# A hybrid decoder trunk on one core: the producers of five TensorE waits moved

## The chip, the cores and the metric

The kernel runs on one core of a Trainium2 chip. The metric is the device time of one execution in microseconds; the kernel before takes 1164.44 us (median of three runs, 1163.22 to 1168.73). The engines are TensorE (PE, with PEld for its weight loads), VectorE (DVE), ScalarE (ACT), GpSimd (POOL) and SyncE (SP), which issues most transfers.

## The reference

512 tokens of width 1024 pass two layers, one even and one odd, and a last RMSNorm. In short:

```python
def _rmsnorm(x, g):
    return x * rsqrt(mean(square(x), -1) + EPS) * g

for i in range(2):
    h = _rmsnorm(x, norm_g)
    z = h @ w_in                       # one combined input projection, with a SiLU gate
    if i % 2 == 0:                     # HGRN2 (8 heads) and RWKV-7 (16 heads)
        y = concat([_rmsnorm(_hgrn2(qa, fa, ia, lb), hg_norm), _rwkv7(rb, kb, vb, wlr, alr, ...)])
    else:                              # MoBA attention (8 heads) and RG-LRU (8 blocks)
        y = concat([_moba(qc, kc, vc), _rglru(xd, conv_w, ...)])
    x = x + (y * silu(gate)) @ w_out
    x = x + (p[i] @ ple_proj[i]) * sigmoid(_rmsnorm(x, ple_norm[i]) @ ple_gate[i])
return _rmsnorm(x, final_norm)
```

## The kernel before

Everything is held transposed, features on the 128 partitions and the 512 tokens along the row, so that the width of 1024 is eight chunks. Every large product is computed in three parts: an f32 operand is split into a high half (rounded to the fast format fp32r) and a low half (what is left), and `split_products` issues high by high, high by low and low by high. The weights lie in 290 units of four 128x128 blocks in the order in which TensorE uses them; SyncE loads a unit into one of four slots, GpSimd splits it (`split_unit`, L357 to L366), and TensorE frees the slot (`units_done`). The high half of an activation is made on ScalarE, its low half on VectorE or GpSimd. The order of each engine's work is written out by hand, and semaphores alone tie the engines together. TensorE's work is one straight stream per layer:

- The begin (even round 0, L838 to L850). The first tile is projected from raw chunks, before the norm is known; between them products with a matrix of ones add up the squares (`first_sums`). ScalarE makes highs and squares, VectorE the lows (`raw_lows`). The root of the sum then scales what was projected raw.
- Eight even rounds (0 to 7), each with eight tiles, among which the small products of both head kinds of this round and the one before are laid. In round 0 there is no round before; its value transposes (`hg_values`, L762) wait for VectorE's first masked copy (`masked`, L1987 by way of a helper).
- The last round (L956) has one tile left and fills up with the products of the per-layer embedding (`embed_tile`, L523) and the first steps of the output projection (`out_steps`, L1033). A step is one output block n and one quarter q of the 16 input chunks; `OUT_STEPS` gives their order, 32 steps for 8 outputs and 4 quarters.
- The gate projection, then four odd rounds (`odd_round`, L1190). The first one too is projected raw in its first four tiles; the chunks are normed and split anew (`odd_high` on ScalarE, `odd_low` on VectorE) for the fifth. `mo_values` (L1112) transposes the values, which VectorE scales (`odd_scaled`, L2488), and `mo_transposes` (L1137) the softmax weights, which VectorE normalises.

VectorE's part of the first odd round stands at L2595 to L2602:

```python
odd_scaled(2, mk)
for c in range(5):
    odd_low(c)
attend(i, 0)
attend(i, 1)
odd_scaled(3, mv)
for c in range(5, KC):
    odd_low(c)
```

## Time and profile before

| | |
|---|---|
| median of three runs | 1164.44 us (1163.22 to 1168.73) |
| the profiled execution | 1168.88 us |
| its span, first to last instruction | 1167.1 us |
| TensorE busy | 1135.8 us (97%) |
| VectorE / GpSimd / ScalarE busy | 795.5 / 671.0 / 460.0 us |
| mean granted TensorE clock | 0.998 of full |
| chain of waits that ended last | TensorE 87%, VectorE 6%, issue 2%, ScalarE 1% |

Busy time is the union of an engine's instructions. Matmuls overlap in the records and their ends are modelled, so the starts of two products that follow each other tell their pace better than their lengths do. An f32 product is two records of a product in the timeline. "issue" is time in which an engine waited for nothing that the profile shows.

### The profile page before, as it was taken

The numbers are of one execution on the slowest core, as the hardware profiler recorded it, in microseconds if no ns is written. First come the engines' busy times: TensorE is split into PE (matmuls) and PEld (weight loads), VectorE is DVE, ScalarE is ACT, GpSimd is POOL, SyncE is SP. The second block draws the span as 40 slices with busy tenths as digits, with TensorE's granted clock in tenths as the row PEclk, the third lists the DMA queues.
The fourth block names the chain that finished last, engine by engine and source line by source line (L and its number), as shares of the span: only waits on it lengthen the run. The fifth ranks groups of instructions, "written<-read, shape, count | busy, mean of one in ns | idle before, by whom it ended". The sixth has DMA issues, their size and how long they took to land.

```text
span 1167.1 us, 31046 instructions
## 1 busy us (share of the span) xinstructions
PE 1135.8 (97%) x12076; PEld 907.8 (78%) x12076; DVE 795.5 (68%) x1348; ACT 460.0 (39%) x873; POOL 671.0 (57%) x618
## 2 busy tenths in 40 slices
PE   7999999999999999999999999999999999999996
PEld 4788878887888878878887778887677777778884
DVE  7884784775857847857667441639968686867637
ACT  5553353433523533435246310226244434352224
POOL 6762552642635625536346567877747575749872
PEclk9999999999999999999999999999999999999999
DMA  6221221221211212212112143332322232223331
GB/s 201 83 70 45 64 67 38 59 65 39 66 57 47 76 39 64 58 39 66 57 47 73 49 145 117 92 98 90 100 64 90 64 90 63 91 62 100 99 90 72
DMA packets 46891, 87.39 MB, mean 75 GB/s; under 512 B 5824, under 2 KB 7104, under 8 KB 46656
## 3 DMA queue, kind: packets, MB, share of 16 engines
q1 hardware_dynamic: 44496, 81.04, 23.8%
q10 hardware_dynamic: 2288, 4.72, 1.2%
q8 instruction: 91, 1.49, 0.5%
q14 instruction: 16, 0.13, 0.0%
HBM read 83.65 MB, written 2.10 MB: 73 GB/s over the span
## 4 chain that ended last, share of the span: by engine, by line
PE 87%; DVE 6%; issue 2%; ACT 1%; DVEq 0%
PE psum L442 84%; PE psum L1145 1%; DVE h_split L2486 1%; PE psum L604 1%; DVE y L1878 1%; DVE mix L1878 1%; DVE h_split L1878 1%; DVE mix L2665 0%; DVE psum L2422 0%; PE psum L766 0%; PE psum L602 0%; DVE mix L2430 0%; ACT mix L1274 0%; DVE mix L2661 0%; DVE psum L2437 0%
## 5 line engine op out<-in xcount | busy, mean ns | idle before, releaser
L442 PE MATMUL psum<-h_split,w_hi 128*128 128x512 f32 x2320 | 743.5, 401 | 12.7 <-DVE h_split L1878 8.6
L442 PEld LDWEIGHTS psum<-h_split,w_hi 128*128 128x128 f32 x2320 | 422.0, 188 | 110.7 <-issue 25.1
L442 PE MATMUL psum<-h_split,w_lo 128*128 128x512 f32 x1160 | 454.1, 391 | 0.0
L363 POOL TENSOR_SCALAR w_hi<-w_raw 128x512 fp32r<-128x512 f32 x290 | 215.8, 744 | 405.0 <-PE psum L442 265.3
L365 POOL TENSOR_TENSOR w_lo<-w_raw,w_hi 128x512 fp32r<-128x512 f32 x290 | 414.1, 1428 | 24.2
L442 PEld LDWEIGHTS psum<-mix 64*64 64x64 f32 (+3 forms) x8256 | 229.9, 138 | 69.7 <-issue 50.9
L1274 ACT ACTIVATE mix<-psum 128x512 f32<-128x512 f32 (+4 forms) x289 | 138.9, 494 | 366.6 <-PE psum L442 216.3
L442 PE MATMUL psum<-mix 64*64 64x64 f32 (+5 forms) x8256 | 270.7, 236 | 4.9 <-issue 4.2
L442 PEld LDWEIGHTS psum<-h_split,w_lo 128*128 128x128 f32 x1160 | 218.0, 188 | 48.0 <-issue 0.7
L1274 ACT ACTIVATE mix<-mix 128x512 f32<-128x512 f32 (+3 forms) x258 | 132.7, 548 | 108.4 <-DVE mix L2403 49.1
L1987 DVE COPY_PREDICATED mix<-mask,psum 128x128 f32<-128x128 uint8 (+1 forms) x192 | 81.8, 470 | 46.5 <-PE psum L442 42.7
L1274 ACT ACTIVATE mix<-psum,mix 128x512 f32<-128x512 f32 (+3 forms) x88 | 53.3, 630 | 91.9 <-PE psum L442 62.9
L1878 DVE SCALAR_TENSOR_TENSOR mix<-mix 128x512 f32<-128x512 f32 (+1 forms) x112 | 86.2, 775 | 3.2
L1878 DVE SCALAR_TENSOR_TENSOR mix<-psum,mix 128x64 f32<-128x64 f32 (+1 forms) x80 | 37.4, 468 | 47.5 <-ACT mix L1274 38.3
L2136 DVE COPY mix<-psum 128x128 f32<-128x128 f32 (+1 forms) x80 | 25.4, 317 | 56.0 <-PE psum L442 55.3
L1274 ACT ACTIVATE h_split<-y 128x512 fp32r<-128x512 f32 x41 | 24.3, 628 | 74.6 <-PE psum L442 74.2
L2022 DVE TENSOR_TENSOR mix<-mix 128x256 f32<-128x256 f32 x56 | 35.0, 624 | 0.1
L2025 DVE TENSOR_TENSOR mix<-mix 128x256 f32<-128x256 f32 x56 | 35.0, 626 | 0.0
L2026 DVE TENSOR_TENSOR mix<-mix 128x256 f32<-128x256 f32 (+6 forms) x56 | 29.4, 525 | 0.0
L2403 DVE TENSOR_TENSOR mix<-mix,psum 128x512 f32<-128x512 f32 x16 | 10.9, 680 | 24.8 <-PE psum L442 24.8
L2330 DVE TENSOR_TENSOR h_split<-y,h_split 128x512 fp32r<-128x512 f32 x10 | 11.5, 1206 | 23.4 <-ACT h_split L1274 23.4
L1882 DVE TENSOR_TENSOR h_split<-mix,h_split 128x512 fp32r<-128x512 f32 x16 | 18.6, 1162 | 12.3 <-ACT h_split L1274 12.3
(150 smaller groups left out, 773.2 us busy)
## 6 DMA issues: line engine op xcount, KB each, us to landing
w_raw<-wall SPq DMA_DIRECT2D x290, 256.0 KB, 2.6
mix<-xT SPq DMA_DIRECT2D x4, 512.0 KB, 6.9
mix<-xT ACTq DMA_DIRECT2D x1, 2048.0 KB, 8.1
out<-mix SPq DMA_DIRECT2D x7, 256.0 KB, 2.5
mix<-pT ACTq DMA_DIRECT2D x2, 512.0 KB, 3.6
mix<-lru_w ACTq DMA_DIRECT2D x4, 256.0 KB, 3.2
mix<-w2a ACTq DMA_DIRECT2D x16, 32.0 KB, 2.2
mask<-mask_u SPq DMA_DIRECT2D x1, 432.0 KB, 7.3
```

Of the source, the lines that this page charges most:

```text
L363: pool.tensor_scalar(w_hi[:, slot, :, :], w_raw[:, slot, :], 1.0, 0.0, ALU.mult, ALU.add).then_inc(sem["w_hi"], 1)
L365: pool.tensor_tensor(w_lo[:, slot, :, :], w_raw[:, slot, :], w_hi[:, slot, :, :].bitcast(F32).rearrange("p k n -> p (k n)"), ALU.subtract) ...
L442: return pe.matmul(o, lhsT, rhs, start=start, stop=stop, skip_group_check=True)
L604: last = pe.transpose(o[:, at], (b_t if n == 1 else k_t)[:, at], ident)
L1274: return act.activation(o, i, func, bias=bias, scale=scale, **kw)
L1878: return dve.scalar_tensor_tensor(out=o, in0=a, scalar=scalar, in1=b, op0=op0, op1=op1)
L1882: dve.tensor_tensor(h_split[:, KC + c, :], hn[:, c % 2, :], h_split[:, c, :].bitcast(F32), ALU.subtract).then_inc(sem["h_ready"], 1)
L1987: return dve.copy_predicated(dst, mask, src)
L2022: dve.tensor_tensor(q_dst, q_src, t_even.to_broadcast([P, nb, m]), ALU.mult)
L2025: dve.tensor_tensor(k_dst, k_src, t_odd.to_broadcast([P, nb, m]), ALU.mult)
L2026: dve.tensor_tensor(tot[lvl].rearrange("p (b m) -> p b m", m=1), t_even, t_odd, ALU.mult).then_inc(sem["hg_lvl"], 1)
L2136: dve.tensor_copy(dst, src).then_inc(sem["rw_pb"], 1)
```

## The change

Five places change.

1. At the begin TensorE multiplies a block of zeros three times before it waits for the first chunk. The zeros and a block of ones are set first on VectorE, and this block (`centre`) takes the place of the loaded ones in `first_sums`. The sums of squares stand earlier between the chunks, the last two ahead of the second tile instead of inside it, and the wait for the loaded constants comes behind all of them. VectorE adds up squares before it prepares constants.
2. In round 0 VectorE makes the first masked copy ahead of level 3.
3. In the last round ScalarE splits the embedding ahead of the table load and the key scale.
4. The step (output 0, quarter 1) moves from the ninth place to the sixth. ScalarE's overwriting of the first quarter waits for one step more, and TensorE asks for split inputs at each step of output 0.
5. In the first odd round GpSimd makes the low halves of chunks 2, 3, 6 and 7, before and after the first split of unit group `g_odd`; VectorE makes 0, 1, 4, then the scaled values, then the two masked maxima, then 5.

TensorE's begin in the order before; `h_split,w_hi` and `h_split,w_lo` are a chunk's three products, `mix,fconst` is a product of squares with the loaded ones:

```order
L442 MATMUL psum<-h_split,w_hi 128x512 [waits raw_ready]
L442 MATMUL psum<-h_split,w_hi 128x512
L442 MATMUL psum<-h_split,w_lo 128x512
L442 MATMUL psum<-mix,fconst 128x512 [waits sq_ready,const_loaded]
L442 MATMUL psum<-h_split,w_hi 128x512 [waits raw_ready,w_ready]
```

These rows stand at the fourth and fifth chunk. The begin of the program now, where the products of zeros and of squares both read `mix` alone:

```order
L460 MATMUL psum<-mix 128x512 [waits preset]
L460 MATMUL psum<-mix 128x512 x2
L460 MATMUL psum<-h_split,w_hi 128x512 [waits raw_ready,w_ready]
L460 MATMUL psum<-h_split,w_hi 128x512
L460 MATMUL psum<-h_split,w_lo 128x512
L460 MATMUL psum<-h_split,w_hi 128x512 [waits raw_ready]
L460 MATMUL psum<-h_split,w_hi 128x512
L460 MATMUL psum<-h_split,w_lo 128x512
L460 MATMUL psum<-mix 128x512 [waits sq_ready]
L460 MATMUL psum<-h_split,w_hi 128x512 [waits raw_ready,w_ready]
```

The first product of squares moved from behind the fourth chunk to behind the second, and `const_loaded` is no longer among its waits.

VectorE in the first odd round before, from the scaled keys on (`waits units_done`) through low halves (`hi_ready`) and masked maxima (`mo_s`, `mo_mask`, `mo_max`) to the first normalisation:

```order
L2491 TENSOR_TENSOR mix<-psum,mix 128x512 [waits units_done]
L2486 TENSOR_TENSOR h_split<-y,h_split 128x512 [waits hi_ready] x5
L1987 COPY_PREDICATED psum<-mask8,fconst 128x128 [waits mo_s]
L2512 TENSOR_REDUCE mix<-psum 128x1 [waits mo_mask]
L2514 TENSOR_SCALAR mix<-mix 128x1 [waits mo_max]
L1987 COPY_PREDICATED psum<-mask8,fconst 128x128 [waits mo_s]
L2512 TENSOR_REDUCE mix<-psum 128x1 [waits mo_mask]
L2514 TENSOR_SCALAR mix<-mix 128x1 [waits mo_max]
L2491 TENSOR_TENSOR mix<-psum,mix 128x512 [waits units_done]
L2486 TENSOR_TENSOR h_split<-y,h_split 128x512 [waits hi_ready] x3
L2519 RECIPROCAL mix<-mix 128x1 [waits mo_exp]
```

The same place on VectorE now:

```order
L2515 TENSOR_TENSOR mix<-psum,mix 128x512 [waits units_done]
L2510 TENSOR_TENSOR h_split<-y,h_split 128x512 [waits hi_ready] x3
L2515 TENSOR_TENSOR mix<-psum,mix 128x512 [waits units_done]
L2011 COPY_PREDICATED psum<-mask8,fconst 128x128 [waits mo_s]
L2536 TENSOR_REDUCE mix<-psum 128x1 [waits mo_mask]
L2538 TENSOR_SCALAR mix<-mix 128x1 [waits mo_max]
L2011 COPY_PREDICATED psum<-mask8,fconst 128x128 [waits mo_s]
L2536 TENSOR_REDUCE mix<-psum 128x1 [waits mo_mask]
L2538 TENSOR_SCALAR mix<-mix 128x1 [waits mo_max]
L2510 TENSOR_TENSOR h_split<-y,h_split 128x512 [waits hi_ready]
L2543 RECIPROCAL mix<-mix 128x1 [waits mo_exp]
```

Four low halves are gone from it, and the second scaling (the values) stands ahead of the maxima. They are on GpSimd now, between splits of weights, in code that no loop holds:

```order
L433 TENSOR_TENSOR h_split<-y,h_split 128x512 [waits hi_ready] x2
L364 TENSOR_SCALAR w_hi<-w_raw 128x512 [waits raw_loaded0,units_done]
L366 TENSOR_TENSOR w_lo<-w_raw,w_hi 128x512 [waits w_hi]
L433 TENSOR_TENSOR h_split<-y,h_split 128x512 [waits hi_ready] x2
L364 TENSOR_SCALAR w_hi<-w_raw 128x512 [waits raw_loaded1,units_done]
```

One unit is split between the two pairs; the next units of this group follow behind the second pair.

The diff, cut to its core:

```diff
-OUT_STEPS = tuple((n, 0) for n in OUT_EARLY) + tuple((n, q) for q in (1, 2, 3) for n in range(KC))
+OUT_STEPS = (tuple((n, 0) for n in OUT_EARLY[:5]) + ((0, 1),) + tuple((n, 0) for n in OUT_EARLY[5:])
+             + tuple((n, 1) for n in range(1, KC)) + tuple((n, q) for q in (2, 3) for n in range(KC)))
...
+            def odd_low(c):
+                pool.wait_ge(sem["hi_ready"], count("hi_ready", 2, c))
+                pool.tensor_tensor(h_split[:, KC + c, :], y[:, KC + c, :], h_split[:, c, :].bitcast(F32),
+                                   ALU.subtract).then_inc(sem["sum_lo"], 1)
+            g_odd = (U_ODD + 10) // SLOTS
...
+            odd_low(2)
+            odd_low(3)
+            split_unit(g_odd, 0)
+            odd_low(6)
+            odd_low(7)
...
-                last = mm(R1[:, :], ones, first_sq[c], c == 0, c == 6)
+                last = mm(R1[:, :], centre, first_sq[c], c == 0, c == 6)
...
-                    t(3, 0, 4)
-                    pe.wait_ge(const_loaded, 64)
+                    pe.wait_ge(sem["preset"], count("preset", 0, 3))
+                    for n in range(3):
+                        mm(R0[:, :], attn[:, 0:P], attn)
+                    t(3, 0, 2)
                     first_sums(0)
-                    t(3, 4, 6)
+                    t(3, 2, 4)
                     first_sums(1)
-                    t(3, 6, 7)
+                    t(3, 4, 5)
                     first_sums(2)
-                    t(3, 7, KC)
+                    t(3, 5, KC)
                     first_sums(3)
-                    t(0, 0, 1)
                     first_sums(4)
                     first_sums(6)
-                    t(0, 1, 4)
+                    pe.wait_ge(const_loaded, 64)
+                    t(0, 0, 4)
...
-                    act.wait_ge(sem["units_done"], U_OUT0 + KC)
+                    act.wait_ge(sem["units_done"], U_OUT0 + KC + 1)
...
+                split_embedding(0)
                 act.preload_act_table_set("natural_log_exp_and_others")
                 key_scale(r)
-                split_embedding(0)
...
                     level(i, 2)
+                    masked(i, 0)
                     level(i, 3)
-                    masked(i, 0)
...
                     odd_scaled(2, mk)
-                    for c in range(5):
-                        odd_low(c)
+                    odd_low(0)
+                    odd_low(1)
+                    odd_low(4)
+                    odd_scaled(3, mv)
                     attend(i, 0)
                     attend(i, 1)
-                    odd_scaled(3, mv)
-                    for c in range(5, KC):
-                        odd_low(c)
+                    odd_low(5)
```

## Rows read from the trace of the kernel before

**Rows 1.** The page: the span, TensorE's busy time, its clock in 40 slices.
```profile
span 1167.1 us, 31046 instructions
PE 1135.8 (97%) x12076; PEld 907.8 (78%) x12076; DVE 795.5 (68%) x1348; ACT 460.0 (39%) x873; POOL 671.0 (57%) x618
...
PEclk9999999999999999999999999999999999999999
```

**Rows 2.** TensorE's waits: waiting line, released by, us in total, times, longest us.
```profile
PE psum L442 <- DVE h_split L1878: 8.6, 3, 7.9
PE psum L442 <- issue: 7.5, 8, 1.5
```

**Rows 3.** Timeline, VectorE and TensorE, begin: start us, us, instructions, [idle before].
```profile
1.07 0.48 DVE L1902 MEMSET mix<- 128x512 f32 x1
...
9.31 1.05 PE L442 MATMUL psum<-h_split,w_hi 128*128 128x512 f32 x2
...
12.33 0.73 PE L442 MATMUL psum<-h_split,w_hi 128*128 128x512 f32 x2 [0.50 <-DVE h_split L1878]
...
13.31 1.12 PE L442 MATMUL psum<-mix,fconst 128*128 128x512 f32 x2
...
15.65 1.02 PE L442 MATMUL psum<-mix,fconst 128*128 128x512 f32 x2
...
17.20 1.02 PE L442 MATMUL psum<-mix,fconst 128*128 128x512 f32 x2
...
22.73 0.62 PE L442 MATMUL psum<-h_split,w_hi 128*128 128x512 f32 x2
...
23.42 0.62 PE L442 MATMUL psum<-h_split,w_hi 128*128 128x512 f32 x2
```

**Rows 4.** Timeline, TensorE and VectorE, round 0.
```profile
46.96 0.40 PE L442 MATMUL psum<-h_split,w_lo 128*128 128x512 f32 x1
48.35 0.63 PE L766 MATMUL psum<-fconst,mix 128*128 128x128 f32 x4 [0.99 <-DVE mix L1987]
...
46.65 0.43 DVE L2022 TENSOR_TENSOR mix<-mix 128x256 f32<-128x256 f32 x1
...
47.47 1.60 DVE L1987 COPY_PREDICATED mix<-mask,psum 128x256 f32<-128x256 uint8 x2
```

**Rows 5.** Timeline of the last round, all engines; the last line is the page's DMA issues.
```profile
622.53 0.37 ACTq L1575 DMA_DIRECT2D mix<-pT  x1
...
624.78 1.28 ACT L1581 ACT_TABLE_LOAD   x1
...
627.37 1.14 ACT L1274 ACTIVATE h_split<-mix 128x512 fp32r<-128x512 f32 x2
...
628.07 3.25 POOL L374 TENSOR_TENSOR h_split<-mix,h_split 128x512 fp32r<-128x512 f32 x2 [3.24 <-ACT h_split L1274]
...
629.87 1.02 PE L442 MATMUL psum<-mix,fconst 128*128 128x512 f32 x2
...
632.19 0.61 PE L442 MATMUL psum<-h_split,w_hi 128*128 128x512 f32 x2
...
mix<-pT ACTq DMA_DIRECT2D x2, 512.0 KB, 3.6
```

**Rows 6.** Timeline, TensorE, output steps.
```profile
681.72 0.40 PE L442 MATMUL psum<-h_split,w_lo 128*128 128x512 f32 x1
...
683.70 0.62 PE L442 MATMUL psum<-h_split,w_hi 128*128 128x512 f32 x2
```

**Rows 7.** Timeline, TensorE and VectorE, first odd round.
```profile
840.03 0.39 PE L442 MATMUL psum<-h_split,w_lo 128*128 128x512 f32 x1
841.33 0.63 PE L1117 MATMUL psum<-fconst,mix 128*128 128x128 f32 x4 [0.91 <-DVE mix L2491]
...
844.53 0.33 PE L1145 MATMUL psum<-fconst,mix 128*128 128x128 f32 x1 [1.23 <-DVE mix L2521]
...
831.46 6.60 DVE L2486 TENSOR_TENSOR h_split<-y,h_split 128x512 fp32r<-128x512 f32 x5
```

More of the change, by code:

```diff
@@ L428, in _ @@
                 output_low(c)
-            with pool.Fori(g_prj + 1, N_UNITS // SLOTS) as g:
+            def odd_low(c):
[3 more added lines that the diff above has]
+            g_odd = (U_ODD + 10) // SLOTS
+            with pool.Fori(g_prj + 1, g_odd) as g:
+                for slot in range(SLOTS):
+                    split_unit(g, slot)
+            odd_low(2)
[3 more added lines that the diff above has]
+            odd_low(7)
+            for slot in range(1, SLOTS):
+                split_unit(g_odd, slot)
+            with pool.Fori(g_odd + 1, N_UNITS // SLOTS) as g:
                 for slot in range(SLOTS):
@@ L459, in half_tile @@
                     if stage is not None:
-                        pe.wait_ge(sem["h_ready"], count("h_ready", stage, c))
+                        if c % 4 < 2:
+                            pe.wait_ge(sem["h_ready"], count("h_ready", stage, 4 * (c // 4) + 2 * (c % 4) + 1))
+                        else:
+                            pe.wait_ge(sem["sum_lo"], count("sum_lo", EV_ROUNDS, c - 2 * (c // 4 + 1)))
                     last = split_products(o, slot, k, h_split[:, c, :], h_split[:, KC + c, :], c == 0, c == KC - 1)
@@ L1047, in out_steps @@
                     c = 4 * q + k
-                    if at % KC == 0:
+                    if n == 0:
                         pe.wait_ge(sem["y_split"], count("y_split", 0, c))
@@ L1895, in split_embedding @@
                                       ALU.subtract).then_inc(sem["p_ready"], 1)
+            dve.memset(attn, 0.0)
+            dve.memset(centre, 1.0)
             for n, v in enumerate((EPS, LN_EPS, 20 * LN2, 1.0, -20 * LN2)):
@@ L1900, in _ @@
                     ins.then_inc(sem["preset"], 1)
-            dve.memset(attn, 0.0)
             dve.memset(psum[:, 4:6, :], 0.0)
@@ L1978, in _ @@
             first_sums(4)
+            first_sums(6)
             constants()
-            first_sums(6)
             lower_bounds()
@@ L2485, in odd_low @@
                 dve.wait_ge(sem["hi_ready"], count("hi_ready", 2, c))
-                dve.tensor_tensor(h_split[:, KC + c, :], y[:, KC + c, :], h_split[:, c, :].bitcast(F32), ALU.subtract).then_inc(sem["h_ready"], 1)
+                dve.tensor_tensor(h_split[:, KC + c, :], y[:, KC + c, :], h_split[:, c, :].bitcast(F32), ALU.subtract).then_inc(sem["h_ready"], 2)
             def odd_scaled(j, dst):
```

## The prediction, made before the changed kernel was run

> **What bounds the kernel now.** I read the page first: TensorE is busy for 1135.8 of a span of 1167.1 us [rows 1], so whatever the change brings must come out of the 31 us in which it stands. Next TensorE's list of waits. It names 17 stalls over 0.15 us, 20.6 us in all, in seven lines: the two largest stand in [rows 2], four are the single stalls on VectorE taken up below, and one is 0.6 us on ScalarE. The largest single one is the first 7.9 us, before the first data. "issue" is eight stalls of 7.5 us together. None lies behind 844.5 us: from there on TensorE never waits that long, so time won earlier is kept to the end. Then the timeline around each stall, on TensorE and on the engine that ends it. The rest of the 31 us is the tail behind the last product, which the change leaves alone.
>
> So the sum goes stall by stall on TensorE. Two prices serve everywhere. A chunk of a tile is three products, a triple: 23.42 − 22.73 = 0.69 us, 0.23 each. A product of squares in plain f32 with the triple behind it takes 17.20 − 15.65 = 1.55, so it alone costs 0.86 [rows 3].
>
> **The begin.** The fourth chunk of the first tile starts at 12.33, when VectorE hands over its low half. From there to the third chunk of the second tile (22.73) are 10.40 us. In them lie seven triples and six products of squares: 7 × 0.69 + 6 × 0.86 = 9.99. The last 0.41 are the pickup after the stall at 12.33 and the wait for the constants ahead of the first sum at 13.31. After the change one product of squares lies ahead of 12.33. It fits: chunks one and two take 1.4 us from 7.90, the squares 0.86, the third chunk 0.7, and some 1.5 us of that stretch remain idle. From 12.33 there are then seven triples, five products of squares and no constants to wait for, with one pickup of 0.1 to 0.2: 9.3 us. Gain 1.1 us. Moving the constants behind the sums on VectorE costs TensorE nothing as long as the second tile's weights and the root come later than that, which they do by microseconds.
>
> The zero products: three f32 products are six passes of twice 0.43 us at the low clock, 5.1 us together by the spacing of two products in the first chunks (1.05 for two against 0.62 later, [rows 3]). They start when VectorE's first memsets are through (the large one among them ends at 1.55 today, [rows 3]), which I put at 2 us, and end about 7, before 7.90. They let chunks one and two run at 0.69 instead of 1.3 to 1.4, 1.3 us in all. But the fourth chunk still cannot begin before 12.33: without them the same work would end at 12.4. So of the 1.1 they carry 0.1, and the order of the squares carries 1.0. The Trainium skill (TensorE: Matmul & The Clock Gate, section "What's actually happening") says that the throttled clock is the default and that activity releases it, by how busy the engine has recently been. By that rule the two pauses behind the zero products might bring the low clock back; the trace speaks against it: pauses of up to 1.5 us [rows 2] left the granted clock at its full level of 2.4 GHz, nine tenths or more in every slice [rows 1] (that it was low before 11 us is read from the spacing alone). The sum would be 1.0 by the rule and 1.1 by the row. Bounds for the begin: 0.7 (a square late at one place) and 1.3.
>
> **Round 0.** Its value transposes start at 48.35; the product before them starts at 46.96 and lasts 0.23, so 1.16 us are lost. They wait for the first masked copy (47.47, two copies in 1.60), which stands behind three operations of level 3 that start at 46.65 [rows 4]. In the new order the copy takes the place at 46.6 and ends at 47.3 to 47.4, and TensorE goes on at about 47.45. Gain 0.9 (1.16 less what is left of the wait and its pickup). What is late next is level 3, by 0.7 us, but TensorE has six more triples of 0.69 to run before it asks for that. Bounds 0.5 and 1.1.
>
> **Last round, embedding.** TensorE starts its last f32 product at 629.87; 1.55 later, at 631.42, one triple should be through. The second triple starts at 632.19, so 0.77 is lost [rows 5]. The wait is called "issue", but GpSimd's two low halves end at 628.07 + 3.25 = 631.32, and those are what it asks for. Now ScalarE makes the high halves before the table load of 624.78. It then has to stand for the embedding itself: issued at 622.53, 3.6 us to landing, so until 626.15. The two copies (1.14) end at about 627.3 instead of 628.5, GpSimd's lows about 630.0. TensorE no longer waits there: gain 0.77. The price is on ScalarE: all that is queued behind (table load, key scale, exponentials, two logarithms) comes 1.4 + 1.14 = 2.5 us later at first, and 1.4 later once the two copies no longer stand in their old place. TensorE asks for the first logarithm 1.4 us after the wait that goes, and for the second another 1.4 later. By my reckoning both have some 0.3 us to spare, so this term is the least safe: upper end 0.8, lower end −0.8 (the gain gone and as much again waited for keys). I take 0.75.
>
> **Output steps.** The product at 681.72 ends its triple at 681.95; the second triple of the next step should start 0.69 later, at 682.64, and starts at 683.70 [rows 6]: 1.06 lost to the normalised last pair. Now a step for output 0's second quarter stands there. Its inputs are the chunks 4 to 7, which are split some microseconds before, and its 2.7 us (four triples) are longer than the wait. Gain 1.05, bounds 0.8 and 1.1. The step is only moved, so no work is added; ScalarE may overwrite the first quarter one step later, with seven steps of 2.7 us still in hand.
>
> **Odd layer, first round.** The value transposes could start at 840.03 + 0.23 = 840.26 and start at 841.33: 1.07 lost. The first transpose of the weights then waits 1.2 more, until 844.53 [rows 7]. Both wait for VectorE, which has five low halves (6.60 us), two masked maxima, the scaled values, three more lows and two normalisations in that order. With four lows on GpSimd and the values scaled ahead of the maxima, VectorE has the values at about 836 and the first weights at about 841.5. TensorE reaches the first transpose at 841.9 to 842.0. Gain 2.3. GpSimd's part: a low half costs it 1.3 to 1.63 (3.25 for two, rows 5). Two from 834.8 on end at 837.4 to 838.1, asked for at 838.8 and 839.5. One split of weights (2.3 to 2.7) and two more lows end at 842.3 to 844.0, asked for at 842.8 and 843.5. So between nothing and 0.5 us is given back there. Later splits run late by the four lows, 5 to 6.5 us, but the units they make are asked for more than that later. Bounds 1.2 and 2.4.
>
> A rule speaks against that part. The Trainium skill (SBUF — State Buffer, section "Who interferes with whom") says that a VectorE instruction with two SBUF inputs contends with a GpSimd instruction that reads SBUF, and that whoever comes second waits. The five lows at 1.32 us each [rows 7] agree. It is the third rival below.
>
> **The sum.** 1.1 + 0.9 + 0.75 + 1.05 + 2.3 = 6.1 us. The profiled execution took 1168.88 (a span of 1167.1 and 1.8 around it), so it would take 1162.8. It stands 4.4 us above the median of the runs; the five waits hang on the program, not on the execution, so I take the 6.1 off the median: 1164.44 − 6.1 = 1158.3, which is 0.52% less. A measurement of this kernel tells about 0.5%, 5.8 us, from no change, so the forecast lies on that edge.
>
> **Rivals.**
> First, the last round stays the bound: the embedding lands later than 626.15 or ScalarE's delay reaches the keys, and the 0.75 turns into about −0.2. Against it stand the 3.6 us of two such transfers. Sum 5.1, time 1159.3.
> Second, the begin or round 0 does not carry: VectorE is busy without a pause ahead of 48 us, so TensorE's 1.1 may turn into a longer wait there. For it speaks that the masked copy ends a VectorE queue; against it that this queue itself starts on tiles that TensorE finishes. Sum 5.0, time 1159.4.
> Third, VectorE and GpSimd hold each other in the odd layer by the rule named: the lows 1.63 each, the last low 0.5 late and VectorE's one low 0.4 late. The odd layer gives 1.4, the sum is 5.2, time 1159.2.
> Fourth, slower: the stalls called "issue". Seven of them (without the one at 631.42) make 7.0 us, up to 1.5 each, in stretches of small products; I read them as code that is not there yet. The change puts twelve more instructions (three f32 products of two passes, with their loads) ahead of everything, so every later boundary of code moves. Should two such stalls of 1.3 fall into each of seven even rounds, they cost 18.2 instead of 7.0: 11.2 − 6.1 = 5.1 slower, 1169.5. It decides from 13.1 us of such stalls on. For it speaks that some rounds have two and some none; against it that a shift of twelve is as likely to remove as to add.
>
> **How the numbers follow.** The forecast itself 0.50 with a range of its own of 1156.3 to 1160.3 (what "issue" and the repeats may add either way); the first rival 0.13, the second 0.12, the third 0.18, the fourth 0.05, several of the first three together 0.02. Lowest: all upper bounds (6.7) and some 3 us of "issue" less, 1154.8. Highest: all lower bounds (1.0 + 0.5 less 0.8, 0.8, 1.2, that is about 2.4), 1162.0. Faster by over 0.5% (below 1158.6): a good half of the forecast, 0.30, and two fifths of the rivals on its side, 0.17: 0.47. Slower by over 0.5%: 0.04, within the fourth. The rest, 0.49, is no change that can be told.
>
> **What would show it.** Right: no stall of TensorE at the five places; the third chunk of the second tile at about 21.6; the transposes of round 0 some 2 us earlier than before; the first weight transpose of the odd layer about 6 earlier. Wrong: a new TensorE wait in the last round between 632 and 641, one on GpSimd's lows at about 843 less the shift, a longer wait before round 0's transposes, or an "issue" line well away from 7 us.

## The result, and the profile after

Twenty runs of each kernel: the kernel before takes 1166.79 us in the median, the changed one 1163.14, a ratio of 0.9962 (95% interval 0.9949 to 0.9975). A second measurement on another chip gave 0.9943 (0.9927 to 0.9960). The change makes the kernel faster by about half a per cent. The forecast of 1158.3 was wrong, and 1163.14 lies outside its range, whose upper end was 1162.0. Two things add up: the three runs that stood for the kernel before (1164.44) lie 2.3 us under its median of twenty, and the gain was 3.7 us (4.3 by the means) where 6.1 was forecast. The second measurement has a gain of 5.8 (6.3 by the means), close to the forecast, in six runs of the changed kernel, so a part of the shortfall in the first may be chance.

The page of the changed kernel, as in [rows 1]:

```profile
span 1162.1 us, 31054 instructions
PE 1139.9 (98%) x12082; PEld 910.1 (78%) x12082; DVE 794.0 (68%) x1345; ACT 460.1 (40%) x873; POOL 674.8 (58%) x622
PEclk9999999999999999999999999999999999999998
```

The profiled execution took 1163.92, 4.96 less than that of before. TensorE is busy 4.1 us longer; the three products of zeros alone make 4.6. Its waits (columns as in [rows 2]):

```profile
PE psum L460 <- issue: 6.8, 5, 2.1
PE psum L460 <- DVE h_split L1901: 2.1, 3, 1.5
PE psum L460 <- DVE bias L1923: 1.7, 1, 1.7
PE psum L787 <- ACT mix L1297: 0.6, 1, 0.6
PE psum L460 <- ACT mix L1297: 0.6, 2, 0.3
```

Behind the begin, four waits are gone (the embedding's, the output step's and the odd layer's two); of round 0's, 0.57 us are left, now on ScalarE. At the begin a wait of 0.41 for a low half remains, now ahead of the third chunk (10.66), where 0.50 stood ahead of the fourth before (12.33). "issue" is as large as before in its sum (6.8 against 7.5), but its longest has grown from 1.5 to 2.1. That stall, in the timeline of TensorE:

```profile
167.75 2.44 PE L460 MATMUL psum<-mix 64*64 64x64 f32 x117
172.32 0.97 PE L460 MATMUL psum<-mix 64*64 64x128 f32 x11 [2.13 <-issue]
173.22 1.22 PE L460 MATMUL psum<-h_split,w_hi 128*128 128x512 f32 x2
174.23 0.63 PE L460 MATMUL psum<-h_split,w_lo 128*128 128x512 f32 x1
177.12 0.66 PE L625 MATMUL psum<-fconst,mix 128*128 128x128 f32 x4
```

The same place before:

```profile
169.74 2.65 PE L442 MATMUL psum<-mix 64*64 64x64 f32 x123
173.89 0.44 PE L442 MATMUL psum<-mix 64*64 64x128 f32 x5 [1.50 <-issue]
174.26 0.73 PE L442 MATMUL psum<-h_split,w_hi 128*128 128x512 f32 x2
174.82 0.40 PE L442 MATMUL psum<-h_split,w_lo 128*128 128x512 f32 x1
176.94 0.65 PE L604 MATMUL psum<-fconst,mix 128*128 128x128 f32 x4
```

The stall comes after 117 small products of this run instead of 123: six products, 12 instructions, earlier, which is what the three zero products added. And behind it the large products take 1.22 and 0.63 where they took 0.73 and 0.40. The table of stretches gives the reason (busy time, granted clock, DMA share, GB/s):

```profile
165.80:172.30 6.50, 4.39 (x160) 1.00 0.28 83
172.50:175.90 3.40, 3.40 (x17) 0.50 0.02 5
175.90:180.00 4.10, 4.10 (x111) 1.00 0.02 4
```

For 3.4 us behind the long stall the granted clock is at its lower level, 0.50 of full, which is 1.2 GHz. From the stall's end to the transposes at 177.12 pass 4.80 us, 3.05 before, for six more small products: the fall costs some 1.4 us beside the 0.6 of the longer stall. So the lead of 2.1 us that the kernel had at round 0 (46.23 against 48.35) is −0.2 at 177.

By the same starts the lead moves further to −1.5 at 414 (among others by a stall of 0.41 that is new and one of 1.67 instead of 1.05), grows with the embedding to −0.7 at 641, to +3.6 at the value transposes of the odd layer (837.70 against 841.33: the output step, the first of the odd layer's two waits, and two stalls "issue" of 1.11 and 0.51 near 666 that this execution does not have), and to +5.0 at the first transpose of the weights.

Each of the 20 runs has its own mean clock. Eight at 0.997 or 0.998 took 1159.0 on the mean, five at 0.996 took 1163.2, and seven from 0.993 to 0.995 took 1165.6. A fall of 3.4 us lowers this mean by 0.0015. It is a rough count of the falls, as the low clock behind the last product, 4.6 to 7.9 us of it in the traces, moves the mean as much. One fall costs some 1.4 us, so the 4.1 between the first two groups must hold something else too, longer stalls for instance; the shares are open. That the first group lies near the forecast of 1158.3 is luck: the forecast started from a baseline 2.3 too low, and from 1166.79 these runs have gained 7.7, not 6.1.

### The profile page after: what moved, and what is told of

It is laid out like the page before. It is cut to its first block, busy times and chain, and to the rows that moved or that the text cites. A ratio compares the mean times of both kernels' runs of the same rounds, so it can differ in the third digit from the quotient of the medians.

```text
span 1162.1 us, 31054 instructions
## 1 busy us (share of the span) xinstructions
PE 1139.9 (98%) x12082; PEld 910.1 (78%) x12082; DVE 794.0 (68%) x1345; ACT 460.1 (40%) x873; POOL 674.8 (58%) x622
## 4 chain that ended last, share of the span: by engine, by line
PE 90%; DVE 4%; issue 2%; ACT 1%; DVEq 0%
PE psum L460 87%; PE psum L1168 1%; PE psum L625 1%; DVE h_split L1901 1%; DVE mix L2689 0%; DVE psum L2446 0%; PE psum L787 0%; PE psum L623 0%; DVE mix L2454 0%; DVE mix L2685 0%; DVE psum L2461 0%; PE psum L823 0%; ACT mix L1297 0%; DVE mix L1901 0%; DVE h_split L1917 0%
## 5 line engine op out<-in xcount | busy, mean ns | idle before, releaser
L460 PEld LDWEIGHTS psum<-mix 64*64 64x64 f32 (+2 forms) x8274 | 234.4, 138 | 77.6 <-issue 56.0
L460 PE MATMUL psum<-mix 64*64 64x64 f32 (+4 forms) x8274 | 281.9, 237 | 9.1 <-issue 6.8
L2545 DVE TENSOR_SCALAR mix<-mix 128x128 f32<-128x128 f32 (+3 forms) x32 | 26.0, 811 | 1.1
```

Of the source, the lines that this page charges most:

```text
L460: return pe.matmul(o, lhsT, rhs, start=start, stop=stop, skip_group_check=True)
L2545: dve.tensor_scalar(prob[:, n % 2, 0:w], prob[:, n % 2, 0:w], m_stat[:, 2, n:n + 1], None, ALU.mult).then_inc(sem["mo_p"], 1)
```

## Where the stalls stand

The stalls called "issue" are read here as waits for the engine's own program, which a DMA queue brings in pieces while it runs. Counting each product as two instructions (weight load and product) and each wait of TensorE's sequencer as one, every stall called "issue" but one, in both kernels, starts at position 192 to 194 in a period of 256: products 1851, 3615, 5501 and 7266 in both, whatever the work there is. The exception is the one at 631.42 before, which the prediction gave to GpSimd. The Trainium skill (Advanced Engine Details and Errata, section "ISA Cache") gives a cache line of 256 instructions; the trace agrees. The list of DMA queues (packets, MB, share of 16 engines) has a queue for them:

```profile
q8 instruction: 91, 1.49, 0.5%
```

That is 16 KB a packet, and TensorE goes on 1.3 to 1.4 us after the end of one, in all twelve of these stalls but one (1.6). The Trainium skill (Runtime: NRT & Kernel Launch, section "Instruction fetch mechanics") says that such fetches are hidden because instructions are dispatched more slowly than they come. Here they are not: 123 products of 64 by 64 and their loads last 2.65 us, and a packet takes 0.9 to 1.7 us with 1.3 to 1.4 behind it, 2.2 to 3.1 together even where it starts at once.

## The experiments

Theory A: the five moves give their 6 us in every execution; stalls for code and the falls of the clock behind the longest take part of it back, and more in the changed kernel than before. The rivals stand in each expectation. Ratios are to the kernel before on the same chip, with 95% intervals. The kernel before had medians from 1166.76 to 1168.84 in the five groups of runs, and two groups on one chip differ by 2 us, so the times of kernels from different groups are compared with that in mind.

**The kernel before, once more.**

> The kernel before, unchanged, to see the granted clock of each of its runs. Theory A (the five gains of 6.1 us are there in every execution of the changed kernel, but falls of the granted clock inside the program, some 1.7 us each, take part of them back in many executions, and they are new): nearly all runs of before show a mean clock of 0.998, that is no fall, and a median of 1166 to 1167 us. Rival B (before has such falls as often as the changed kernel, so they cancel, and one of the five gains is smaller in most executions): clocks from 0.993 to 0.998 as in the changed kernel, the slower runs at the lower clocks.

1168.82 us, ratio 0.9991 (0.9979 to 1.0003): no different, as it must be, and the chips differ by 2 us. Theory A's clause that its clock hardly falls failed: six of 12 runs stood at 0.996 and one at 0.995, and the profiled one had a stall of 1.77 at 174.62 with a fall of 3.4 us behind it. Over all 111 runs of before in these experiments, 11 stood at 0.995 or lower and 28 at 0.996. Of 26 of the changed kernel it was eight and eight.

**Without the zero products.**

```diff
-                    for n in range(3):
-                        mm(R0[:, :], attn[:, 0:P], attn)
```

> The changed kernel without the three products of zeros: 12 instructions of TensorE less, so that every later boundary of its code lies where it lay before. Theory A: the order of the squares keeps its 1.0 us, the zeros were worth 0.1; the stalls called issue go back to the places of before (about 7 us in all, none over 1.6), falls of the clock become rare and the median is 1159 to 1161 us. Rival B: 0 to 0.3 us slower than the changed kernel, 1163 to 1164, with the same spread. Rival C (the zeros matter by themselves, because they bring the clock up 6 us earlier): the first tile runs at the low clock up to 11 us, and the median is 1.5 us above the changed kernel, 1164 to 1165.

1161.01, 0.9932 (0.9913 to 0.9951): no slower than the changed kernel, although round 0 starts at 47.80 instead of 46.23. It is lower than the first measurement (0.9962) and not to be told from the second (0.9943). There is no fall in the profiled run, although one of its stalls, 1.81, is longer than theory A allowed; the stalls make 5.9. The time is theory A's, but the begin is as rival C has it: without zeros the first square runs at the low clock by its spacing (the table of stretches reads 1.00 there all the same); this square and the triple behind it take 2.99 us (10.29 to 13.28) instead of 1.55, and the third chunk of the second tile starts at 22.67 instead of 21.05, no earlier than before (22.73):

```profile
10.29 1.91 PE L460 MATMUL psum<-mix 128*128 128x512 f32 x2
11.21 1.84 PE L460 MATMUL psum<-h_split,w_hi 128*128 128x512 f32 x2
13.28 0.85 PE L460 MATMUL psum<-h_split,w_hi 128*128 128x512 f32 x2
```

**A triple between the small products.** In `even_round`:

```diff
                     state_sums(r, True)
+                    t(4, 2, 3)
                     output_sums(r, True)
```

and every later piece of tiles 4 and 5 begins one chunk further on.

> The changed kernel with one triple of large products put between the small ones of each even round (chunk 2 of tile 4 ahead of the output sums, each later triple of tiles 4 and 5 one place earlier). A block of 256 instructions in that stretch then lasts 0.7 us longer. Theory A: each of the stalls called issue in the small products (2.1, 1.0, 1.7 and 1.6 us in the profiled execution) becomes 0.5 to 0.7 shorter, the clock falls rarely, and the median is 3 to 5 us below the changed kernel, 1158 to 1160. Rival B: only the stalls shrink, 2 us, and the spread of the clocks stays. Rival D (the triple is missed where it stood): new waits on VectorE or ScalarE between the last levels or ahead of level 2, 0 to 3 us slower than the changed kernel.

1165.17, 0.9980 (0.9962 to 0.9997). It came as rival D has it: the stall behind 170 us is gone, but seven new waits of 0.32 on VectorE stand where the triple is missed, and one stall of 1.94 with a fall remains.

**Other positions of the code.** Tiny products ahead of the first chunk move all later code. One zero product and 38 tiny ones, then three zeros and 36, three zeros and 18:

```diff
                     for n in range(3):
                         mm(R0[:, :], attn[:, 0:P], attn)
+                    for n in range(36):
+                        mm(R0[0:64, 0:64], attn[0:64, 0:64], attn[0:64, 0:64])
```

> The changed kernel with one product of zeros and 38 tiny ones (64 by 64) at the begin in place of the three, 144 more instructions ahead of everything, so that each boundary of 256 instructions falls 72 products earlier in the work. By the spacing of the products in the trace, several blocks of the even rounds then last 2 to 2.9 us instead of 3.2 to 3.6. Theory A: the stalls called issue make 9.5 to 10 us instead of 7, some above 2 us, the clock falls two or three times in most runs, and the median is 1166 to 1170. Rival B (place of the boundary does not matter, the stalls hang on the load of the queues): as the changed kernel within 1 us.

1161.24, 0.9936 (0.9920 to 0.9953), stalls of 2.3 us, no fall. The sign was wrong: I had taken the length of a block as the measure, but a block of 2.05 us passed without a stall because the next had been fetched during the 5.8 us before it (two packets begin in those, at 495.33 and 498.89, and none in the block itself). The tiny products were slow, too (10.4 us at the low clock, with the one of zeros), and round 0 came at 51.83: 5.6 us were lost at the begin and won back behind it.

> The changed kernel, unchanged, beside the next three on one chip. Theory A (stalls called issue at every 256th instruction, and falls of the clock behind the longest of them, eat part of a gain of 6 us): a ratio of 0.995 to 0.997, again spread over some 10 us, the runs at clocks of 0.995 and less 4 to 7 us above those at 0.997 and 0.998. Rival B (the gain of the first measurement was small by chance): a ratio of 0.993 to 0.995 as without the zeros.

1160.98, 0.9943, over 5.8 us; four of six runs with a clock of 0.996 or less. By the ratio this is rival B: the first measurement was small partly by chance. By the clocks the falls are as frequent as there.

> The changed kernel with 36 tiny products (64 by 64) behind the three of zeros, 144 more instructions; at the full clock, which is there from 5.3 us on, they take 72 times 0.0216 us, 1.6 us, and end about when the first chunk comes. Theory A: the boundaries lie where they lay with one product of zeros and 38 tiny ones, the stalls called issue make 2 to 3 us instead of 7, no clock falls, and the begin costs nothing (round 0 at 46.2 to 46.4, not 51.8): 5 us below that kernel, 1155 to 1157, a ratio near 0.990. Rival B (that kernel was good because its clock came up late, at 17.2 us, not because of its boundaries): stalls of 6 to 7 us and times as the changed kernel's.

1158.01, 0.9920 (0.9908 to 0.9933), all five runs within 1 us, no clock under 0.997. That is what theory A expects; the waits:

```profile
PE psum L460 <- issue: 2.4, 2, 1.2
PE psum L460 <- DVE bias L1925: 1.7, 1, 1.7
PE psum L787 <- ACT mix L1299: 0.6, 1, 0.6
```

Only the begin missed: the 36 took 4.4 us, and round 0 came at 48.06.

> The changed kernel with 18 tiny products behind the three of zeros, 72 more instructions. Theory A: every stall called issue begins 36 products earlier in the work than in the changed kernel, at positions of 192 modulo 256 in the stream as before; their sum is another one than 7 us, between 2 and 10 (the first shift of 144 was expected to be the worst and gave 2.3, so no sign is forecast), and the median follows it: 1163 plus the change of the sum, with 1.7 for each fall of the clock. Rival B (places do not matter): stalls in the same products as in the changed kernel, 6 to 7.5 us, and its time.

1160.77, 0.9937 (0.9919 to 0.9954). The stalls stand in other products (3.6 us in three), at the same position in the stream; one of 1.70 is followed by a fall.

**The kernel before with parts of the begin.**

```diff
+                    pe.wait_ge(sem["preset"], count("preset", 0, 3))
+                    for n in range(3):
+                        mm(R0[:, :], attn[:, 0:P], attn)
                     t(3, 0, 4)
```

> The kernel before with nothing but the three products of zeros ahead of the first chunk (and the memset of the zeros first). Theory A: the first two chunks run at the full clock, but the fourth chunk still waits for 12.3 us, so the begin gains 0.1 to 0.3; the boundaries move by 12 instructions as in the changed kernel, so the stall behind 170 us grows from 1.5 to about 2.1 and the clock falls more often: 0 to 2 us slower than before. Rival C (the early full clock is worth more than a tenth): 1 to 1.5 us faster than before.

1169.90, 1.0037 (1.0017 to 1.0057): 3.1 us slower by the medians and 4.1 by the means, more than either theory expected, six of seven runs at 0.994 or 0.995. Repeated on another chip:

> The kernel before with the three products of zeros alone, a second time and beside the next two. If its 4 us of loss belong to the kernel: again 1.002 to 1.006 of before, clocks of 0.994 to 0.996. If they belonged to that hour and chip: within 0.2% of before.

1170.30, 1.0028 (1.0009 to 1.0047), seven of 12 at 0.994 or 0.995. In its profiled run a stall of 2.40 goes with a fall twice as long, in the timeline and in the table of stretches:

```profile
169.75 2.44 PE L442 MATMUL psum<-mix 64*64 64x64 f32 x117
174.59 1.11 PE L442 MATMUL psum<-mix 64*64 64x128 f32 x11 [2.40 <-issue]
```

```profile
170.00:174.20 4.20, 2.18 (x116) 1.00 0.27 68
174.20:181.00 6.80, 6.41 (x84) 0.50 0.01 2
```

So a part of one of the five edits, taken alone, makes the kernel slower, by 3 to 4 us. Is it the 12 instructions or the early full clock? Four kernels: before with three tiny products instead (12 instructions, late clock), before with zeros and 61 tiny (early clock, 256 instructions, so every boundary back on its product), and the changed kernel with zeros and 61, or with three tiny.

> The kernel before with three tiny products (64 by 64, 12 instructions) where the three of zeros stood in the last experiment, which made it 4 us slower with two falls of the clock in most runs. Theory A (it is the place of the code's boundaries, moved by 12 instructions): falls as there, clocks of 0.994 to 0.996, 2 to 4 us slower than before. Rival E (it is the clock, which the large zeros bring up 6 us earlier, not the boundaries): no more falls than before, clocks of 0.997 and 0.998, within 0.5 us of before.

1166.54, 1.0000 (0.9986 to 1.0014), no run under 0.996. A mean of 0.997 doesn't exclude a fall, though: the one trace of this kernel (1171.41 us, 0.997) holds a stall of 2.13 with a fall behind it, again in the timeline and the table of stretches:

```profile
174.57 0.65 PE L442 MATMUL psum<-mix 64*64 64x128 f32 x11 [2.13 <-issue]
```

```profile
175.10:178.50 3.40, 3.40 (x27) 0.50 0.02 5
```

> The kernel before with the three products of zeros and 61 tiny ones on the four quarters of the array in turn: the clock comes up early, and with 256 more instructions every boundary falls on the product it fell on before. The tiny ones take 122 times 0.0216 us, 2.6, and end 1 to 1.2 us after the first chunk has come; the fourth chunk's wait hides that. Theory A (the boundaries, moved by 12): as before within 0.2%, clocks of 0.997 and 0.998. Rival E (the early clock): 1.002 to 1.005 of before, clocks of 0.994 to 0.996.

1168.01, 1.0000 (0.9985 to 1.0014), two of 12 at 0.995. In its trace the clock falls at the begin, behind two pauses that are shorter than any stall that was followed by a fall:

```profile
11.26 0.74 PE L442 MATMUL psum<-h_split,w_hi 128*128 128x512 f32 x2 [0.84 <-DVE h_split L1883]
12.95 0.96 PE L442 MATMUL psum<-h_split,w_hi 128*128 128x512 f32 x2 [0.72 <-DVE h_split L1883]
```

```profile
10.00:13.30 3.30, 1.74 (x7) 1.00 1.06 377
13.30:16.70 3.40, 3.40 (x7) 0.50 0.72 280
```

Round 0 came at 50.42 there, 2.1 later than before, so its time, equal to that of before, contains a loss at the begin.

> The changed kernel with 61 tiny products behind the three of zeros: 256 more instructions than without both, so that every boundary falls on the same product as before, while the clock still comes up at 5.3 to 7 us. The tiny ones end about 1.2 us after the first chunk has come, 0.5 of that reaches round 0. Theory A (boundaries): stalls of before (5.9 us in the changed kernel without zeros), few falls, 1159 to 1162 us, a ratio of 0.993 as without the zeros. Rival E (early clock): two falls in most runs, clocks of 0.994 to 0.996, a ratio of 0.996 to 0.998.

1164.17, 0.9984 (0.9970 to 0.9997), no run under 0.996. The clocks are theory A's, the ratio is higher than either theory's. Round 0 came at 50.65, 2.9 us later than without zeros and tiny products (47.80). That is 0.0024 of the 0.0052 by which the ratio exceeds that kernel's; the rest is not explained, and the only trace is of the fastest of the 12 runs (1160.95).

> The changed kernel with three tiny products in place of the three of zeros: the 12 instructions stay, so the boundaries are the changed kernel's, but the clock comes up late, at 11 to 14 us. The begin loses 1.3 to 1.6 us by that (round 0 at 47.5 to 47.9). Theory A: falls as in the changed kernel, so 1.3 to 1.6 us above it: a ratio of 0.9955 to 0.998. Rival E: few falls, and a ratio of 0.993 to 0.9945 as without the zeros.

1162.24, 0.9964 (0.9947 to 0.9981), two of 12 at 0.995 or lower. The ratio is theory A's, the clocks are nearer to rival E's.

In the kernel before, neither alone costs time. With both, the 12 instructions and the early clock, 13 of 19 runs stood at 0.995 or lower and the time was 3 to 4 us longer; with one of them it was two of 24, with neither 11 of 111. In the changed kernel the clocks point the same way (eight of 26 with both, two of 24 with one, none of six with neither), but that can be chance, and the times don't show it. Why the two together do it in the kernel before is open: it would take the DMA queues' order in many executions, and there is one trace of each kernel.

**The five moves without the code's part.**

> The kernel before with the three products of zeros and 36 tiny ones, and none of the five moves: its boundaries lie as in the changed kernel with 36 tiny ones, which took 1158.0 us. Theory A: stalls called issue of 2 to 3 us instead of 6 to 7, no falls, so 3.5 to 5 us faster than before, 1162 to 1163.5; and the changed kernel with the same 36 stays 5.5 to 6.5 us below it, which is the sum of the five moves without the code's part. Rival B: the five moves are worth 4 us and this kernel is at 1162 or below relative to a before of 1167.

1162.50, 0.9965 (0.9953 to 0.9978), stalls of 2.1 us, no fall. Position, with none of the five moves, gives 4.2 us. The changed kernel with the same 36 is 4.5 us lower (5.2 by the ratios), and has lost 1.5 at the begin.

> The changed kernel with 36 tiny products as in the one that took 1158.0, but on the four quarters of the array in turn, so that they should take 1.6 us instead of the 4.4 measured there and end when the first chunk comes. Round 0 at 46.3 to 46.9 instead of 48.1; the boundaries are the same, so stalls of 2.4 us and no falls: 1.2 to 1.7 us less, 1156.4 to 1157.0, a ratio of 0.9905 to 0.991. If the begin's gain is lost again further on (VectorE or the data end round 0's wait): 1158.

1156.25, 0.9900 (0.9878 to 0.9921), within 1.4 us. The 36 products use the four quarters of the array and two banks in turn, so they end before the first chunk; round 0 at 46.50. Its slowest run is faster than any run of those two. Against the kernel before with the same positions it is 6.1 us lower by the means (7.6 by the ratios); 0.4 of that is what the slow tiny products cost the other's begin (round 0 at 48.75, 48.35 before). The three kernels ran on three chips.

**Single terms.** The odd layer's part undone in the kernel of 1158.01, the masked copy and the embedding's split in that of 1156.25:

> The changed kernel with the 36 tiny products, and the first odd round as it was before (all eight low halves on VectorE, values scaled behind the maxima). Theory A: the two waits at the value transposes and at the first transpose of the weights are back (0.9 and 1.2 us idle), and the time is 2.1 to 2.5 us above the 1158.0 of the same kernel with the odd part: 1160.1 to 1160.5. The third rival of the prediction (GpSimd and VectorE hold each other): 1.4 us above, 1159.4.

1159.97; both waits are back (0.90 and 1.24). 2.1 us by the means, 2.9 by the ratios: as the prediction's term, and above the third rival's 1.4.

> The changed kernel with 36 tiny products in turn (1156.25 us), with VectorE's masked copy of round 0 behind level 3 again. The prediction's term: 0.9 us slower, 1157.1. By the trace, in which TensorE then waits 0.55 us for ScalarE's copy out of the bank instead of 0.98 for the masked copy: 0.4 us slower, 1156.6 to 1156.8, the wait back at 0.95 to 1.0.

1155.98; the wait is back (0.97), round 0 0.8 later, but the time is no longer: by 200 us the two traces are 0.24 apart, as this one has stalls of 1.15 us there where the other has 1.64. The 0.8 did not carry. This kernel and the next ran on another chip than the one of 1156.25, so differences of some tenths stay open.

> The same kernel with ScalarE's split of the embedding behind the table load and the key scale again. The prediction's term: 0.75 us slower, 1157.0, the wait of 0.53 in the last round back (called issue, in truth for GpSimd's low halves). Its first rival (the gain is lost to later logarithms): no change, 1156.2.

1156.63; the wait of 0.53 is back; 0.2 slower by the means, 0.4 by the medians, between the two expectations and too small to tell from either.

## Why the prediction was wrong, step by step

**The baseline.** Three runs were taken for the kernel before. Their median lies 2.3 us under that of twenty. The prediction saw that the profiled execution stood 4.4 above the median and took the lower figure; it was the three runs that were low, by chance. From 1166.79 the same sum gives 1160.7.

**The begin: right in size, wrong in its split.** 1.1 was forecast, the third chunk of the second tile starts 1.7 us earlier in one trace and 1.05 in the other (21.05 and 21.68; the kernel before has 22.73 and 23.18 in its two traces, so this is good to half a microsecond). But the order of the squares was to carry 1.0 and the zeros 0.1. Alone the order carries 0.1 (22.67), and the zeros nothing (23.54 and 22.90); only both together give the gain. "It fits" counted a square at 0.86 us, its time at the full clock, and the full clock is what the zeros bring; at the low one the square and its triple hold TensorE for 2.99. Each part was priced with the other one in place.

**Round 0: 0.9 forecast, 0.4 found.** The copy came first as said, but what was late next was not level 3:

```profile
44.86 0.73 DVE L2011 COPY_PREDICATED mix<-mask,psum 128x256 f32<-128x256 uint8 x1
45.60 0.58 ACT L1297 ACTIVATE mix<-psum 128x512 f32<-128x512 f32 x1
46.23 0.66 PE L787 MATMUL psum<-fconst,mix 128*128 128x128 f32 x4 [0.57 <-ACT mix L1297]
```

The copy ends at 45.59, TensorE could go on at 45.66, and it waits until ScalarE has emptied the bank at 46.18. The gain of 0.4 is under the term's lower bound of 0.5, and undoing the move lengthened no run that could be told.

**Embedding.** The wait of 0.53 is gone, without a new one between 632 and 641, so the first rival is out. The embedding's landing is what ScalarE waits for now:

```profile
623.94 0.37 ACTq L1598 DMA_DIRECT2D mix<-pT  x1
627.70 1.15 ACT L1297 ACTIVATE h_split<-mix 128x512 fp32r<-128x512 f32 x2 [1.53 <-DMA mix<-pT]
```

The lead grows by 0.77 there, between the traces of before and after and between those with and without the move, where 0.75 was forecast. In the times it is 0.2 to 0.4; the stalls elsewhere differ between those traces.

**Output step and odd layer: as forecast.** Their three waits are gone. Between the two kernels with 36 tiny products, which have no stall for code there, the lead grows by 2.16 from 636 to the value transposes (1.05 and 1.07 were forecast) and by 1.33 more to the weights. GpSimd's pairs end at 835.15 and 840.22, VectorE has the values at 833.5:

```profile
832.21 2.94 POOL L433 TENSOR_TENSOR h_split<-y,h_split 128x512 fp32r<-128x512 f32 x2
837.25 2.97 POOL L433 TENSOR_TENSOR h_split<-y,h_split 128x512 fp32r<-128x512 f32 x2
832.81 0.69 DVE L2515 TENSOR_TENSOR mix<-psum,mix 128x512 f32<-128x512 f32 x1
839.56 0.33 PE L1168 MATMUL psum<-fconst,mix 128*128 128x128 f32 x1
```

A low half costs GpSimd 1.47, inside the 1.3 to 1.63, and VectorE's four cost 1.1 to 1.24, less than the 1.32 of before [rows 7]: the third rival did not come. That 1.32 is a mean of lows from 1.10 to 1.78, each beside work of GpSimd, whereas the low of 843.4, with GpSimd idle, took 0.68. So the times fit the rule that the prediction named, but the change made it no worse.

**What ate the gain: the fourth rival's mechanism, with the wrong price.** "issue" was read as code that is not there yet, rightly; the price was the sum of the stalls, and that hardly moved (7.0 to 6.8). The step that failed is the sentence that pauses of up to 1.5 us left the clock at its full level: it put the term for falls of the clock at nothing. It was true of that execution, and it was used to set aside the rule of the Trainium skill (TensorE: Matmul & The Clock Gate, section "What's actually happening") that activity sets the clock. The runs agree with the rule: after stalls of 1.60, 1.70, 1.77, 1.93, 1.94, 2.13 and 2.40 us the granted clock fell to 1.2 GHz for 3.4 us or 6.8; after others of up to 1.88 it did not. In one trace it fell at the begin behind two pauses of 0.84 and 0.72, the case that the prediction had set aside. The trace shown before held a stall of 1.5, a tenth of a microsecond from the shortest that was followed by a fall, and the range had no term for it. In the changed kernel's trace the longest stall grew to 2.13 and the fall behind it cost some 1.4, more than the 1.1 by which that pair of traces (4.96) fell short of 6.1. That the code's position takes part of the gain is shown: the same moves with the boundaries elsewhere have stalls of 2.4 and 2.5 and no fall in their traces, and take 1158.0 and 1156.3 us. How much of the shortfall in the 20 runs is longer stalls, how much falls and how much chance is open.

**The range.** Its upper end added up every term's lower bound, and nothing for the clock or the baseline; the baseline alone was off by 2.3, more than a third of the gain. (The sum of the lower bounds prints the begin as 1.0; its total of 2.4 comes out with the begin's own bound of 0.7.)

## What to carry to other kernels

Where an engine's program is long and unrolled, adding twelve instructions at its start moves every later boundary of code: price it by runs with a few different lengths, not by the instructions' own time, and look for the length at which dense runs of short instructions don't wait; here that was worth 4.2 us, as much as the five moves at first (4.3). Price parts of a change that share a clock or a wait once together and once each alone. Before a gain of half a per cent is forecast, the spread of the baseline belongs in the range: a median of three runs was 2 us off.

## What the runs showed of the hardware

Stalls for code of 1.60 to 2.40 us were followed, in eight of the traces, by 3.4 or 6.8 us at half the granted clock; so the stall of 2.13 us cost 3.5. In a ninth trace two pauses of 0.84 and 0.72 us at the begin were followed by 3.4 us of it. VectorE's low halves took 0.68 us with GpSimd idle and up to 1.78 beside its work. By their starts, products of 64 by 64 on one quarter of the array and in one bank come 59 ns apart (72 passes from 6.34 to 10.53 us), and 15 ns apart where four quarters and two banks take turns (72 passes from 6.08 to 7.14). At the low clock (by the first large products behind them, which take 1.22 and 1.05 us for two against 0.63 later) they are 107 ns apart on one quarter (76 passes from 3.70 to 11.76), so tiny products are no way to fill the time before the clock is up.
